# Merging, output product and scores of five prompt tiles and the sample run, moved in pieces into the expert stage

### Which function is being tuned?

```python
def layer(h, p_i, conv_prev, attend, ...):
    q, k, v, logf, glu, ga, gc = in_projection(h, g_mix, w_in, b_f)   # u = rmsnorm(h); u @ w_in
    att = attend(q, k, v, logf) @ w_att_proj                          # 512 -> 1024
    conv = conv_branch(glu_ext, w_dw, b_dw, ln_g, ln_b, w_conv_proj)  # 512 -> 1024
    merged = jax.nn.sigmoid(ga) * att + jax.nn.sigmoid(gc) * conv
    h = h + merged @ w_out                                            # 1024 x 1024
    h = h + peer(rmsnorm(h, g_ffn), w_pq, sub_keys, exp_u, exp_v)
    h = h + (p_i @ w_ple) * jax.nn.sigmoid(rmsnorm(h, g_ple) @ w_ple_gate)

def peer(u, w_pq, sub_keys, exp_u, exp_v):       # per block of 128 tokens
        q = (xb @ w_pq).reshape(PEER_BLOCK, PEER_HEADS, 2, HALF_KEY)
        s = jnp.einsum('thpd,pnd->thpn', q, sub_keys)      # scores: 8 heads x 2 x 128 keys
        sv, si = lax.top_k(s, TOPK)                        # 16 of 128, for each half
        ...
        g = jax.nn.softmax(tv, axis=-1)
        ue = exp_u[eidx]                                   # 8 x 16 rows of 1024 per token
        ve = exp_v[eidx]
        a = jax.nn.gelu(jnp.einsum('td,thkd->thk', xb, ue), approximate=False)
        return jnp.einsum('thk,thkd->td', g * a, ve)
```

### What was edited?

`merge` and `out_tokens` are gone. `first_tokens` does the same work for the first three tiles (384 tokens) alone, in one stage: gate products still split into three float32r products, projections and output product in plain float32, merged rows kept in SBUF. `key_weights` also writes the key weights to DRAM. The other five tiles and the sample tile (672 tokens) are merged, multiplied and scored inside `experts`, in pieces that are placed in slots, four to a unit: 32 merging pieces (a gate half and a projection half of 336 tokens each, plain float32) in slots 6 to 37, twelve output pieces from slot 41, 24 score jobs from slot 58 to 88. Their weights are loaded during the expert stage. Their results take the PSUM banks that the V sums and the tail use later. Once the U rows are all in, the V rows take the U buffers too, so that their ring has sixteen. New small functions in `experts` (normalizing, transposing, storing rows) do what their counterparts in `out_tokens` did.

```diff
+NA = 3
+TA = NA * P
+TB = T - TA
+CB = TB // 2
...
+def first_tokens(nc, sh, io, attT, yT, u2A):
...
+            for y in range(NG2):
+                pool.wait_ge(g_loaded[y % 4], 16 * (y // 4) + 16)
+                if y >= 2:
+                    pool.wait_ge(e["gate_ready"], y - 1)
+                pool.tensor_copy(high[:, y % 2, :, :], gw[:, y % 4, :, :]).then_inc(e["w_high"], 1)
+                pool.wait_ge(e["w_high"], y + 1)
+                pool.tensor_tensor(low[:, y % 2, :, :], gw[:, y % 4, :, :], high[:, y % 2, :, :], ALU.subtract).then_inc(e["w_split"], 1)
 
...
+            def gate(y):
+                pe.wait_ge(e["w_split"], y + 1)
+                if y >= 2:
+                    pe.wait_ge(e["sig_made"], y - 1)
+                out = pb[2 * (y % 2)][:, 0:TA]
+                for k in range(KD):
+                    if y == 0 and k % 4 == 0:
+                        pe.wait_ge(e["u_split"], k // 4 + 1)
+                    pe.matmul(out, high[:, y % 2, k, :], u_high[:, k, :], start=k == 0, stop=False)
+                    pe.matmul(out, low[:, y % 2, k, :], u_high[:, k, :], start=False, stop=False)
+                    last = pe.matmul(out, high[:, y % 2, k, :], u_low[:, k, :], start=False, stop=k == KD - 1)
+                last.then_inc(e["gate_ready"], 1)
+
...
+            def project(y):
+                pe.wait_ge(p_loaded[y % 4], 16 * (y // 4) + 16)
+                if y >= 2:
+                    pe.wait_ge(e["weighed"], y - 1)
+                x = (attT, yT)[y % 2]
+                for k in range(AC):
+                    last = pe.matmul(pb[2 * (y % 2) + 1][:, 0:TA], pw[:, y % 4, k, :], x[:, k, 0:TA], start=k == 0, stop=k == AC - 1)
+                last.then_inc(e["proj_ready"], 1)
...
-                        out, cols_ = pb[t % 2][f][0:n, :], slice(f * 512, (f + 1) * 512)
-                        pe.matmul(out, high[:, k, tok], whigh[:, k, cols_], start=k == 0, stop=False)
-                        pe.matmul(out, high[:, k, tok], wlow[:, k, cols_], start=False, stop=False)
-                        last = pe.matmul(out, low[:, k, tok], whigh[:, k, cols_], start=False, stop=k == KD - 1)
+                        last = pe.matmul(ob[t % 2][f][:, :], mT[:, k, t * P:(t + 1) * P], wout[:, k, f * 512:(f + 1) * 512],
+                                         start=k == 0, stop=k == KD - 1)
                     last.then_inc(e["prod_ready"], 1)
...
+                for made in wk_made:
+                    hold(sp, made, WS * i + 2, e["passed_s"])
+                sp.dma_start(sh.wk_s[ds(i - 1, 1)].rearrange("a p n -> p (a n)"),
+                             wk[:, ds(i - 1, 1), :, :].rearrange("p a k n -> p (a k n)")).then_inc(sh.keys_stored, 16)
+            for made in wk_made:
+                sp.wait_ge(made, NQ + 2)
...
+    def v_slot(v):
+        if v < VX:
+            return V, v % NV, v_in[v % NV], v // NV, v - NV
+        at, lap = (v - VX) % (NU + NV), (v - VX) // (NU + NV)
+        if at < NV:
+            return V, at, v_in[at], VX // NV + lap, (v - NV if lap == 0 else v - NU - NV)
+        return U, at - NV, u_in[at - NV], TOPK * NUNIT // NU + lap, (None if lap == 0 else v - NU - NV)
 
...
-    def jobs_of(n):
-        return range(4 + PER * n, min(4 + PER * n + PER, NJOB))
-
+    FIRST = ((0, 0), (0, 1), (1, 0), (2, 0), (1, 1), (2, 1), (0, 2), (1, 2), (2, 2), (0, 3), (1, 3), (2, 3))
+    JOBS = FIRST + tuple((t, q) for q in range(4) for t in range(NA, NT + 1))
+    NFIRST, NJOB = len(FIRST), len(JOBS)
+    NLATE = NT + 1 - NA
+    NHALF = 4 * KD
+    MIX, OUT, SCORE = 6, 41, 58
+
+    def job_slot(j):
+        return j - 2 if j < NFIRST else SCORE + (j - NFIRST) * 4 // 3
+
+    def mix_slot(x):
+        return MIX + x
+
+    def out_slot(y):
+        return OUT + y * 4 // 3
+
+    def turn_slot(l):
+        return out_slot(2 * l + 1) + 6
+
+    WLOAD = job_slot(NJOB - 1) // 4
...
+    def place(piece, slot):
+        bank = min(range(5 if slot < 30 else 3), key=lambda b: last_in[b])
+        order[piece], bank_of[piece], use_of[piece] = len(order) + 1, bank, uses[bank]
+        last_in[bank] = len(order)
+        uses[bank] += 1
...
+
+            def load_late_w(i):
+                if i >= 2:
+                    made(sp, "proj", 4 * (i - 2) + 3)
+                for at, w, k, col in ((0, io["w_in"], KD, COL_GA), (8, io["w_att_proj"], AC, 0),
+                                      (12, io["w_in"], KD, COL_GC), (20, io["w_conv_proj"], CK, 0)):
+                    sp.dma_start(zw[:, i % 2, at:at + k, :], w_view(w)[:, :, col + i * P:col + (i + 1) * P]).then_inc(late_w[i % 2], 16)
...
+            def load_late_out():
+                sp.wait_ge(e["late_mixed"], 2 * KD)
+                for k in range(KD):
+                    sp.dma_start(woB[:, k, :], w_view(io["w_out"])[:, k, :]).then_inc(e["late_out_loaded"], 16)
+                sp.dma_start(gain[:, :], io["g_ffn"].to_broadcast([P, D])).then_inc(e["late_gain_loaded"], 16)
+                load_late_x(0)
...
+            def store_late_rows(l):
+                t, n = NA + l, rows[NA + l]
+                evicted(sp, "out", 2 * l)
+                evicted(sp, "out", 2 * l + 1)
+                sp.dma_start(sh.h_s[t, 0:n], xB[0:n, l % 2, :]).then_inc(late_stored[l % 2], 16)
+                sp.wait_ge(e["late_normed"], l + 1)
+                sp.dma_start(sh.x_s[t, 0:n], uO[0:n, l % 2, :]).then_inc(late_stored[l % 2], 16)
...
+            def load_late_keys(q):
+                if q < 2:
+                    made(sp, "out", 2 * NLATE - 1)
+                else:
+                    made(sp, "job", NFIRST + NLATE * (q - 2) + NLATE - 1)
+                sp.dma_start(wkB[:, q % 2, :, :].rearrange("p k n -> p (k n)"), sh.wk_s[q]).then_inc(late_keys[q % 2], 16)
...
-                if v >= NV:
-                    pool.wait_ge(e["v_free"], v - NV + 1)
+                ring, at, sem, lap, before = v_slot(v)
+                if before is None:
+                    pool.wait_ge(e["u_free"], TOPK * NUNIT)
...
             def score(j):
-                t, q = j // 4, j % 4
-                n = rows[t]
-                if j >= 2:
-                    pe.wait_ge(e["job_copied"], j - 1)
+                t, q = JOBS[j]
+                n, l = rows[t], t - NA
+                if t < NA:
+                    if q >= 2:
+                        pe.wait_ge(first_keys[q % 2], 16)
+                    x, w, tok = u2A, wkA, slice(t * P, t * P + n)
+                else:
+                    pe.wait_ge(late_keys[q % 2], 16 * (q // 2 + 1))
+                    evicted(pe, "turn", 2 * l)
+                    evicted(pe, "turn", 2 * l + 1)
+                    x, w, tok = u2B, wkB, late_rows(l)[1]
+                out = take("job", j)
                 for k in range(KD):
-                    last = pe.matmul(wb[j % 2][0:n, :].rearrange("p (a n) -> p a n", n=P), u2T[:, k, t * P:t * P + n],
-                                     wk[:, k, 4 * q:4 * q + 4, :], start=k == 0, stop=k == KD - 1)
-                last.then_inc(e["job_ready"], 1)
+                    last = pe.matmul(out[0:n, :], x[:, k, tok], w[:, q % 2, k, :], start=k == 0, stop=k == KD - 1)
+                last.then_inc(e["piece_ready"], 1)
...
+            def late_gate(x):
+                i, c, r = x // 4, x // 2 % 2, x % 2
+                if x == 0:
+                    pe.wait_ge(e["late_u_loaded"], 32)
+                pe.wait_ge(late_w[i % 2], 64 * (i // 2 + 1))
+                out = take("gate", x)
+                for k in range(KD):
+                    last = pe.matmul(out[:, 0:CB], zw[:, i % 2, 12 * r + k, :], uB[:, k, late_cols(c)], start=k == 0, stop=k == KD - 1)
+                last.then_inc(e["piece_ready"], 1)
+
+            def late_proj(x):
+                i, c, r = x // 4, x // 2 % 2, x % 2
+                out = take("proj", x)
+                for k in range(AC):
+                    last = pe.matmul(out[:, 0:CB], zw[:, i % 2, 12 * r + 8 + k, :], (attT, yT)[r][:, k, late_cols(c, TA)],
+                                     start=k == 0, stop=k == AC - 1)
+                last.then_inc(e["piece_ready"], 1)
+
+            def late_out(y):
+                n, tok = late_rows(y // 2)
+                if y == 0:
+                    pe.wait_ge(e["late_mixed"], 2 * KD)
+                    pe.wait_ge(e["late_out_loaded"], 16 * KD)
+                out = take("out", y)
+                for k in range(KD):
+                    last = pe.matmul(out[0:n, :], mB[:, k, tok], woB[:, k, y % 2 * 512:(y % 2 + 1) * 512], start=k == 0, stop=k == KD - 1)
...
+            def late_turn(y):
+                l, f = y // 2, y % 2
+                n, tok = late_rows(l)
+                pe.wait_ge(e["late_normed"], l + 1)
+                out = take("turn", y)
+                for k in range(4):
+                    last = pe.transpose(out[:, k * P:k * P + n], uO[0:n, l % 2, (4 * f + k) * P:(4 * f + k + 1) * P], sh.ident[0:n, 0:n])
+                last.then_inc(e["piece_ready"], 1)
...
```

(218 more changed lines are left out.)

367 lines of the change are left out of this document (181 added, 186 removed).

### Where does the old version spend its time?

The page is one execution under the profiler, slowest core; times in us unless marked ns, Lnnn a source line. Parts: engine busy times, 40 slices in busy tenths (PEclk is TensorE's granted clock), DMA queues, the critical chain, the costliest instruction groups (busy, mean ns, idle before and its releaser), DMA issues.

```text
span 4854.1 us, 42717 instructions
## 1 busy us (share of the span) xinstructions
PE 2603.7 (54%) x12741; PEld 1338.2 (28%) x12741; DVE 2450.1 (50%) x7843; ACT 719.8 (15%) x1238; POOL 2168.3 (45%) x2218
## 2 busy tenths in 40 slices
PE   6965989779899764332333343343343243343355
PEld 6963546368676321000100010010010010010012
DVE  2013655331145885665566566666565666655201
ACT  2013536220112110010011011001001010001001
POOL 2300000021101446666666666666666666666542
PEclk9987989889999877555655565565565566665677
DMA  4136687621235889999999999999999999999984
GB/s 124 44 73 207 227 288 235 243 81 57 86 132 162 308 308 365 382 363 351 379 350 364 367 342 366 362 370 367 363 346 358 362 362 358 371 366 366 327 288 145
DMA packets 502686, 1373.12 MB, mean 283 GB/s; under 512 B 52351, under 2 KB 146232, under 8 KB 502470
## 3 DMA queue, kind: packets, MB, share of 16 engines
q0 software_dynamic: 304416, 1108.48, 60.3%
q1 hardware_dynamic: 198062, 262.19, 16.9%
HBM read 1330.34 MB, written 40.57 MB: 282 GB/s over the span
## 4 chain that ended last, share of the span: by engine, by line
POOL 17%; DVE 16%; issue 12%; DMA 11%; another core or an unknown queue 8%; PE 5%; ACT 0%; POOLq 0%; DVEq 0%; SPq 0%; ACTq 0%
POOL exp_V L1952 9%; POOL exp_U L1940 8%; DMA exp_U<-in_exp_u,exp_idx 6%; DVE exp_U L2243 6%; DMA exp_V<-in_exp_v,exp_idxT 4%; DVE exp_picked L2229 4%; PE exp_ps_y L2005 2%; DVE exp_si L2193 1%; PE exp_ps_w L2035 1%; PE exp_ps_w L1972 1%; DVE exp_sv L2190 1%; DVE exp_s L2196 0%; DVE exp_sif L2200 0%; DVE exp_cidx L2211 0%
## 5 line engine op out<-in xcount | busy, mean ns | idle before, releaser
L2005 PE MATMUL exp_ps_y<-exp_V,exp_spread 128*32 128x512 f32 x4224 | 906.8, 1001 | 1899.4 <-DMA exp_V<-in_exp_v,exp_idxT 1701.8
L2243 DVE CUSTOM_DVE_ANT_0 exp_U<-exp_ps_x,exp_U 128x1024 f32<-128x1024 f32 x1056 | 1246.1, 1222 | 567.9 <-DMA exp_U<-in_exp_u,exp_idx 504.5
L1952 POOL DMA_INDIRECT exp_V<-in_exp_v,exp_idxT x1056 | 1000.0, 947 | 664.6 <-issue 307.4
L1940 POOL DMA_INDIRECT exp_U<-in_exp_u,exp_idx x1056 | 1001.7, 949 | 599.9 <-issue 295.6
L2005 PEld LDWEIGHTS exp_ps_y<-exp_V,exp_spread 128*32 128x32 f32 x4224 | 174.9, 153 | 2580.4 <-issue 2580.4
L348 POOL CAST merge_w_high<-merge_w 128x1024 fp32r<-128x1024 f32 x16 | 19.4, 1213 | 825.3 <-DMA merge_w<-in_w_in 825.3
L1972 PE MATMUL exp_ps_w<-ffn_wk,ffn_u2T 128*128 128x512 f32 (+1 forms) x576 | 272.3, 636 | 58.6 <-issue 48.9
L2229 DVE SCALAR_TENSOR_TENSOR exp_picked<-exp_iota,exp_tif,exp_cidx 128x70 f32<-128x70 f32 x1056 | 241.1, 289 | 87.8 <-DVE exp_picked L2229 64.2
L1972 PEld LDWEIGHTS exp_ps_w<-ffn_wk,ffn_u2T 128*128 128x128 f32 (+1 forms) x576 | 111.7, 196 | 219.6 <-issue 211.5
L967 PE MATMUL att_ps_x<-all_ident,att_pages 128*128 128x128 f32 x1024 | 141.3, 282 | 55.3 <-DMA att_pages<-in_cache_k 51.3
L1130 ACT ACTIVATE att_kT<-att_ps_x 128x512 f32<-128x512 f32 x256 | 139.7, 599 | 194.6 <-PE att_ps_x L967 194.6
(11 more groups left out here) (294 smaller groups left out, 3727.8 us busy)
## 6 DMA issues: line engine op xcount, KB each, us to landing
att_pages<-in_cache_k SPq DMA_DIRECT2D x256, 256.0 KB, 3.8
att_pages<-in_cache_v SPq DMA_DIRECT2D x256, 256.0 KB, 4.8
exp_U<-in_exp_u,exp_idx POOLq DMA_INDIRECT x1056
exp_V<-in_exp_v,exp_idxT POOLq DMA_INDIRECT x1056
inproj_w<-in_w_in SPq DMA_DIRECT2D x20, 512.0 KB, 4.0
merge_w<-in_w_in SPq DMA_DIRECT2D x16, 512.0 KB, 3.9
keys_w<-in_w_pq SPq DMA_DIRECT2D x16, 512.0 KB, 4.8
score_rows<-exp_score_rows SPq DMA_DIRECT2D x32, 256.0 KB
```

The costliest lines, as they stand in the source:

```text
L1940: pool.indirect_dma_start(U[:, r % NU, :], None, io["exp_u"][0], bass.IndirectOffsetOnAxis(idx[:, tile_of(n) % 2, h * TOPK + k:h * TOPK + ...
L1952: pool.indirect_dma_start(V[:, v % NV, :], None, io["exp_v"][0], bass.IndirectOffsetOnAxis(idxT[:, t % 2, token:token + 1], 0))\
L2005: x = pe.matmul(yb[f][g * NS:(g + 1) * NS, :], spread4[:, g, m, :], V[:, (v + g) % NV, f * 512:(f + 1) * 512], start=m == 0, stop=final, s ...
L2243: dve.tensor_tensor_reduce(out=row, in0=xb[:, :], in1=row, scale=1.0, scalar=0.0, op0=ALU.mult, op1=ALU.add, accum_out=dots[:, n % 2, k:k ...
```

### How long did it take before?

| | before |
|---|---|
| time, median of 3 | 4,820.62 us (4,819.19 to 4,828.86) |
| the profiled execution: its own time, its span | 4,855.87 us, 4,854.1 us |
| busy: PE, DVE, ACT, POOL | 54%, 50%, 15%, 45% of the span |
| DMA, whole span | 1,373 MB, 283 GB/s |
| of it the U and V rows (gathers issued by GpSimd) | 1,108 MB, 60.3% of 16 engines' span |
| a merging weight pair: one gate's 8 x 3 products of 352 tokens | evictions 3.8 us apart |
| a 128x512 plain float32 product of scores, 48 instructions (two for each product) | 22.55 us |
| first units: from a unit's first dot product to the next unit's | 30.6 us (1,593.5 to 1,624.1) |
| a cast, a subtraction of one 128x1024 weight on GpSimd (merging) | 1.04, 2.37 us |

### Faster or slower?

Run time went down by 2.8%.

| | before | after |
|---|---|---|
| time, median | 4,824.74 us of 4 runs | 4,696.52 us of 4 runs (4,686.70 to 4,709.61) |
| ratio | | 0.9722, 95% interval 0.9696 to 0.9748 |
| the profiled execution: its own time, its span | 4,855.87 us, 4,854.1 us | 4,709.61 us, 4,707.8 us |
| first U gather issued | 1,537.5 us | 1,250.0 us |

The kernel became 128 us faster. The forecast was 4,605 us, range 4,540 to 4,690; the median lies 6.5 us above that range and 92 us above the forecast.

A forecast was written before the change was run, and what follows sets the result against it. It took TensorE as the limit before the expert stage, then VectorE, then DMA at 362 GB/s. Minus 280, plus 8, 30 and 66, minus 45 gave about minus 220 us: 4,605 us, range 4,540 to 4,690.

The forecast's parts named there:

- the early stage: Merging and output product before the expert stage, cut to three tiles: from 470 to about 190 us, minus 280 us.
- the wider V ring: V-only end, at 297 GB/s over 260 us: doubling its buffers could bring it near 362 GB/s, minus 45 us at most.
- storing the key weights: Ahead of the first scores, writing the key weights to DRAM: plus 8 us.
- The term for TensorE in the first units: Units 1 to 9: merging products need 27 to 32 us of TensorE per unit against VectorE's 31; plus 30 us in all.
- The term for the stretch behind unit 10: Behind unit 10: about 24 MB enter a saturated DMA stretch; at 362 GB/s plus 66 us.
- the way in which the kernel could end slower: TensorE at half clock: units 1 to 9 plus 190 us, units 10 to 22 plus 150, ending near 4,945; slower 0.04.

### Why was the prediction too low?

The direction was right. Of the five terms, the early stage and the wider V ring came out as forecast, and storing the key weights cost less. The term for TensorE in the first units was near in size by luck. The term for the stretch behind unit 10 failed: it was made of bytes alone, and a wait in that stretch was not seen.

**The early stage.** Forecast: merging and output product fall from 470 to about 190 us, and storing the key weights costs 8. Measured: the new first stage takes 178 us, 6.74 us for each gate weight with its projection against the forecast of 6.8, and the first U gather is issued at 1,250.0 us in place of 1,537.5, 78 us behind that stage where it was 75 us behind the output product, so that the stores of the key weights cost about 3. That is 287.5 us gained against 272 forecast. (The forecast took 41 us for the three output tiles; the measured 22.55 us for 24 such products make 45 for their 48. The difference is too small to matter.) The kernel's gain of 128 us comes from here and, with 43 us, from the V ring; what lies between gave the rest back.

**TensorE's load in the first units.** Forecast: 30 us over units 1 to 9, and, as the way in which the kernel could end slower, a TensorE at half clock that needs 54 us per unit. Measured: 41 us are lost up to unit 10, but 35 of them in units 0 to 2. There VectorE waits for the first score loads (14.6 and 9.6 us), which stand behind score jobs too; no run took these waits away. Units 3 to 7, with merging pieces in all four slots, take 30.5 to 32.0 us each, where they took 29.6 to 30.8 before, and units 3 to 9 together lose 6 us. So the load that was priced at 30 cost about 6, and the sum came near its forecast by luck. The granted clock from 1,400 to 1,650 us was 0.91 of 2.4 GHz, not half.

**The late bytes: the step that failed.** Forecast: behind unit 10 about 24 MB enter a stretch that DMA limits, and at 362 GB/s they cost 66 us; nothing else was charged to that stretch. Measured: the kernel loses 251.5 - 94.0 = 158 us of its lead (how much earlier than the kernel before it reaches the same unit of one tile and one head) from unit 10 to unit 27, 92 more than forecast. (That the median misses its forecast by 92 us too is chance: in the same two traces the early part gained 20 us more than forecast, the first units lost 11 more, the end regained 7 more, and the traces differ by 18 us more than the medians.) Of the 158 us, 137 are lost in units 13 to 21. In units 15 to 21 the DMA was not even full: 301 GB/s, 81% busy.

The main cause, with 117 us, is the order of one queue, which the change turned round. SyncE's list for a unit had the load of the scores for three units ahead first, and the stores of the unit's score jobs behind it; in the changed kernel the stores come first:

```diff
             for n in range(LAST + 1):
+                for j in range(2, NJOB):
+                    if job_slot(j) // 4 == n:
+                        store_job(j)
...
                 if n + 3 < NUNIT:
                     load_scores(n + 3)
...
-                for j in jobs_of(n):
-                    store_job(j)
```

One early unit needs that (its scores are made in the unit that loads them), the late ones don't; but a score load waits, in this program, until every store issued so far has landed. The jobs also moved: they stood ahead of a unit's V sums on TensorE, and now stand between them, behind waits for V rows. V rows are gathered behind U rows; U rows wait for VectorE's dot products; those wait for the pick, VectorE's choice of experts from the scores; and the pick waits for the load of the scores. The chain closes on itself once per unit, and its length, 62 us, is the unit's time, where these units took 48 us on average before. VectorE's share of it is a wait of 21 to 26 us in each of units 14 to 21. With nothing changed but this load issued ahead of the stores from unit 10 on, the kernel took 4,579.87 us in place of 4,696.52, units 15 to 21 fell from 432.5 to 328 us, and the wait was gone. The same work on TensorE (232 and 225 us busy in those units) and the same transfers were still there, so neither explains the 117 us. Without this wait the kernel lies 25 us under the forecast of 4,605 us and inside its range. That the place of the jobs between the V sums is needed for the loop was not tried.

On the waits of TensorE the Trainium skill, "PSUM — Partial Sum Buffer", section "Engine vs sequencer instructions", says that matmuls start and complete in program order. The trace agrees: TensorE stood 25.5 us for V rows, until 2,076.8 us, with a score job next in its list, and ran that job only behind the V sum.

**What bytes really cost.** With the score load issued ahead, the lead over the kernel before falls from 250.9 us at unit 10 to 220.8 at unit 15, stands at 230.3 at unit 22, falls to 211.0 at unit 27, and is 233.6 at unit 61. So 40 us are lost at the deepest, where 66 had been charged, and 17 in the end, and most of what is lost stands beside waits. About 30 us go in units 13 and 14, where the same trace shows TensorE waiting 24 us for VectorE's sums of the output pieces, and the V sums behind them. In unit 25 VectorE waits 16.2 us for scores once more (23.6 us with the load in its old place): there SyncE's queue stands for 157.5 us before a load of residual rows for the tail, with the score loads behind it. Units 15 to 21 lose nothing, at 391 GB/s.

So the 362 GB/s of the steady part was taken for a ceiling and was none; the page of the kernel before has slices of 121 us at 379 and 382 GB/s. It is the rate with little beside GpSimd's gathers; the plain transfers that SyncE issues (the hardware queue) came partly on top. But only partly: in a kernel that loads another 19 MB in those seven units, the stretch took 42 us more in the trace, at 404 GB/s, and the kernel 38 us more in the median, give or take some 27.

The Trainium skill, "DMA: Bandwidth & Descriptors", section "Where 436 GB/s comes from", gives a ceiling of 435 GB/s for the ports and about 358 GB/s as a core's share of the DRAM, and says that for transfers between DRAM and SBUF the second binds. It did not bind here: one core alone ran at 391 and 404 GB/s over more than 300 us, above the share and below the ports.

**The V ring of sixteen.** Forecast: up to 45 us. Measured: with the ring kept at eight to the end the kernel took 4,739.77 us, 43 more than with sixteen, and the time from the last U gather to the last V gather was 246 us in place of 200. The forecast and its mechanism held.

The step that misled was to price a stretch by its limit before the change. The prediction asked what each engine and the DMA would have to do in units 10 to 22, and each had room; it did not follow the new pieces through the lists of five queues, where the score load was put behind stores that had moved to a later point of the unit. The period of 62 us could not be read from the trace before, but the new order of the load and the stores stood in the code of the change.

Left open: the 35 us of units 0 to 2, some 30 us of units 13 and 14 and the wait in unit 25 are placed by the traces, and no run took them away.

### What carries over to other kernels?

When work is moved into a pipelined stage, write down for every queue what now stands in front of the stage's own loads; a load that waits behind a store of unrelated, later work can close a loop through all engines, although each of them has spare time. A stretch in which neither an engine nor the DMA is full and units take the same time to within 2%, as here, is a sign of such a loop: look for the wait that recurs once per unit, and issue what it waits for ahead of what it does not need. A saturated rate is not a fixed price per byte: measure what added bytes cost in the stretch itself.

### What did the runs show of the hardware?

With little beside GpSimd's row gathers the DMA moved 358 to 367 GB/s in the steady part of the traces (2,280 to 4,280 us and 2,300 to 4,300 us), and with 12 and 31 MB of plain transfers issued by SyncE beside the gathers the same 16 DMA engines moved 391 and then 404 GB/s, busy for the whole time (units 15 to 21, 328 and 370 us). The first 10 MB that came in addition took no time that shows; with 19 MB more the traces, one execution each, show 2.2 us per MB, and the gathers fell from 353 to 320 GB/s.
